# The levels of a triangular inverse: masks moved ahead of the product, copies divided between two engines

### Which function is being tuned?

```python
def step(S, inp):
    r_t, w_t, k_t, v_t, kk_t, kka_t = inp
    sa = jnp.einsum('bhvk,bhk->bhv', S, kk_t)
    S = (S * w_t[:, :, None, :]
         - sa[..., None] * kka_t[:, :, None, :]
         + v_t[..., None] * k_t[:, :, None, :])
    y_t = jnp.einsum('bhvk,bhk->bhv', S, r_t)
    return S, y_t
...
y = wkv7_scan(rh, heads(decay), kh, vh, kk, kk * ah)
y = head_group_norm(y, lnx_w, lnx_b)
bonus = (jnp.sum(rh * kh * r_k, axis=-1, keepdims=True) * vh)
y = (y + bonus.reshape(bsz, t, D_INNER)) * jax.nn.silu(g)
return y @ w_out, v_first
```

### What was edited?

The masks of the five levels are no longer applied to the low product, but by GpSimd to the scores before it, into two alternating tiles (LEVEL) that take the place of NTG's memory; the mask constant is transposed for that. What remains between the low and the up product is a copy out of PSUM: VectorE takes the first head, ScalarE the second. The second mask of MK on VectorE comes after level 0's copy. The keys' turned tile is copied by VectorE instead of ScalarE. The bonus product goes from VectorE to ScalarE (a copy out of PSUM) and GpSimd (the product). On TensorE the mixed values come before the low product of level 4, and the own-value products into the outputs come between that level's low and up product; two filling products move with them. ScalarE's load of the table for the logarithm comes after the copies of the mixed values.

```diff
     put("level_first", twice(below(1).T))
-    put("level_mask", np.concatenate([twice(below(1 << k)) for k in range(1, LVL)], 1))
+    put("level_mask", np.concatenate([twice(below(1 << k).T) for k in range(1, LVL)], 1))
     put("scan_keep", np.tile((np.arange(T) % HD != 0), (P, 1)))
...
         XK = sbt(ctx, "XK", [P, TB, 2, P])
+        ntg_at = -(-nc.sbuf_base // 32) * 32
         NTG = sbt(ctx, "NTG", [P, TB, 2, P])
+        LEVEL = [nc.alloc_sbuf_tensor_at(f"level{n}", [P, 2, TB, HD], F32, offset=ntg_at + 4 * T * n) for n in range(2)]
+        SHARED = 5
         tok = {n: sbt(ctx, f"{n}_tok", [P, TB, P]) for n in ("kd", "be", "v")}
...
                     .then_inc(S("kfac"), 1)
+            def rate(n):
                 pool.wait_ge(S("kfac"), n + 1)
...
+            def bonuses(n, p):
+                pool.wait_ge(S("bsum"), n + 1)
+                pool.wait_ge(S("vT"), n + 1)
+                apart(pool)
+                pool.tensor_tensor(bonus[:, p, :], bonus[:, p, :], vT[:, :], ALU.mult).then_inc(S("bonus"), 1)
+
+            def level(c, lv):
+                pool.wait_ge(S("la"), 2 * c + 2)
+                if lv > 1:
+                    pool.wait_ge(S("low_mm"), LV * c + lv - 1)
+                apart(pool)
+                pool.tensor_tensor(LEVEL[lv % 2][:, :, :, :], LA[:, :, :, 0, :],
+                                   over2(C["level_mask"][:, lv * HD:(lv + 1) * HD]), ALU.mult).then_inc(S("level"), 1)
+
             def step(c, p=None):
...
                 last = c == IC - 1
+                level(c, 0)
+                level(c, 1)
+                bonuses(c, q)
+                level(c, 2)
+                if last:
+                    out_halves(range(8))
+                level(c, 3)
+                level(c, 4)
                 if not last:
...
                 if last:
-                    pool.wait_ge(S("inv0"), 2 * IC)
-                    out_halves(range(10))
+                    out_halves(range(8, 10))
                 if c > 0:
                     halved("ysq", c - 1)
+                if not last:
+                    rate(c + 1)
                 if more(c):
...
             prepare(0, 0)
+            rate(0)
             read_halves(0)
...
+            def bonus_copy(n, p):
+                act.wait_ge(S("bsum_mm"), n + 1)
+                need(act, S("plus"), n - 1)
+                act.activation(bonus[:, p, :], GK[:, :], ACT.Copy).then_inc(S("bsum"), 1)
+
             def values(n):
...
+            def head_low(c, lv):
+                act.wait_ge(S("low_mm"), LV * c + lv + 1)
+                act.activation(low[:, 1, :, :], thin(X[1][:, 0:half]), ACT.Copy).then_inc(S("low1"), 1)
+
             def outputs(c):
...
                 swapped(c, 0)
+                head_low(c, 0)
                 if last:
-                    y_whole(8, 9, 10, 11, 12, 13)
+                    y_whole(8, 9, 10)
+                swapped(c, 1)
+                head_low(c, 1)
+                if last:
+                    y_whole(11, 12, 13)
                 turned(c, 0)
-                swapped(c, 1)
                 swapped(c, 2)
+                head_low(c, 2)
                 turned(c, 1)
...
                 swapped(c, 3)
+                head_low(c, 3)
                 turned(c, 2)
...
                     tanh_rate(c + 1, 1 - q)
-                turned(c, 3)
                 if last:
...
                 swapped(c, 4)
-                act.preload_act_table_set("natural_log")
+                head_low(c, 4)
                 act.wait_ge(S("mv_mm"), c + 1)
...
                     act.activation(XK[:, :, h, HD:P], thin(from_[:, 0:half]), ACT.Copy).then_inc(S("mv"), 1)
+                act.preload_act_table_set("natural_log")
                 if not last:
...
                 if not last:
+                    bonus_copy(c + 1, 1 - q)
                     values(c + 1)
...
             split(1, "k")
+            bonus_copy(0, 0)
             values(0)
...
                             pe.wait_ge(S("wlo_k"), n + 1)
-                            need(pe, S("bonus"), n)
+                            need(pe, S("bsum"), n)
                         else:
...
                 else:
-                    pe.wait_ge(S("turned"), 4 * c + k - 1)
+                    pe.wait_ge(S("turned"), 3 * c + k - 1)
                 src = (kap, vT, bet, kd)[k]
...
                 pe.wait_ge(S("inv"), inv_count(c, lv))
+                pe.wait_ge(S("level"), LV * c + lv + 1)
                 apart(pe)
...
                         for j in range(2):
-                            m = pe.matmul(X[h][rows[j ^ h], cols(b)], LA[rows[j], h, b, 0, :], inv[rows[j], h, b, :],
+                            m = pe.matmul(X[h][rows[j ^ h], cols(b)], LEVEL[lv % 2][rows[j], h, b, :], inv[rows[j], h, b, :],
                                           start=True, stop=True)
...
                 pe.wait_ge(S("low"), LV * c + lv + 1)
+                if lv < SHARED:
+                    pe.wait_ge(S("low1"), SHARED * c + lv + 1)
                 pe.wait_ge(S("swap"), 2 * ((LV + 1) * c + lv + 1))
...
                     pe.wait_ge(S("vT"), c + 1)
-                pe.wait_ge(S("turned"), 4 * c + 4)
+                pe.wait_ge(S("turned"), 3 * c + 3)
+                pe.wait_ge(S("kd_turned"), c + 1)
                 apart(pe)
...
                         if n == 0:
-                            pe.wait_ge(S("bonus"), IC)
+                            pe.wait_ge(S("bsum"), IC)
                         else:
...
                     fill(keys, 0, 3)
+                mixed_values(c)
...
                 low_products(c, 4)
-                mixed_values(c)
-                up_products(c, 4)
-                fill(keys, 0, 3)
-                if not first:
-                    variances(c - 1)
-
                 need(pe, S("ysq"), c)
...
                                   start=(b == 0), stop=False, skip_group_check=True)
-                fill(values, 2, 3)
+                up_products(c, 4)
+                fill(keys, 0, 3)
+                if not first:
+                    variances(c - 1)
+                fill(values, 4, 3)
...
                 m.then_inc(S("tkg_mm"), 1)
-                fill(values, 12, 9)
+                fill(values, 10, 9)
...
-            def bonuses(n, p):
-                dve.wait_ge(S("bsum_mm"), n + 1)
-                dve.wait_ge(S("vT"), n + 1)
-                need(dve, S("plus"), n - 1)
-                dve.tensor_tensor(bonus[:, p, :], GK[:, :], vT[:, :], ALU.mult).then_inc(S("bonus"), 1)
-
             def finished(c, p):
...
                     dve.wait_ge(S("low_mm"), LV * c + lv + 1)
-                    dve.tensor_tensor(low[:, :, :, :], heads(0), over2(C["level_mask"][:, lv * HD:(lv + 1) * HD]),
-                                      ALU.mult).then_inc(S("low"), 1)
+                    if lv < SHARED:
+                        dve.tensor_copy(low[:, 0, :, :], thin(X[0][:, 0:half])).then_inc(S("low"), 1)
+                    else:
+                        dve.tensor_copy(low[:, :, :, :], heads(0)).then_inc(S("low"), 1)
...
                 dve.wait_ge(S("mk_mm"), c + 1)
-                for h in range(2):
-                    masked(MK[:, h], ROT[h][:, :], "mk")
+                masked(MK[:, 0], ROT[0][:, :], "mk")
...
                 states(2)
+                masked(MK[:, 1], ROT[1][:, :], "mk")
                 if last:
...
                 masked_low(3)
+                dve.wait_ge(S("turn_mm"), 4 * c + 4)
+                dve.tensor_copy(tok["kd"][:, :, :], ROT[1][:, :].rearrange("p (b t) -> p b t", t=P))\
+                    .then_inc(S("kd_turned"), 1)
                 if last:
...
                         out_split(0)
-                    bonuses(c + 1, 1 - q)
...
             split(1, "k", 0, 1)
-            bonuses(0, 0)
             run(step)(dve)
...
                 state(IC - 1, 1, i)

```

### Where does the old version spend its time?

One profiled execution on the slowest core, in us unless ns is written; L12 is line 12 of the kernel. 1 busy time (PEld: TensorE's weight loads), 2 busy tenths in 40 slices (PEclk: granted clock), 3 DMA queues, 4 the chain that ended last, 5 costly groups with the idle time before them and its releaser, 6 DMA issues.

```text
span 2045.9 us, 43870 instructions
## 1 busy us (share of the span) xinstructions
PE 1886.3 (92%) x18912; PEld 1475.6 (72%) x18912; DVE 1253.5 (61%) x1787; ACT 884.2 (43%) x1368; POOL 294.1 (14%) x282
## 2 busy tenths in 40 slices
PE   4999779999999999899999999999888699999997
PEld 3677657676777767578888888887665478888885
DVE  6572168787777777544555554546557677787522
ACT  5342255646656466433222222334445354444321
POOL 3000033543535444400000000000000000000000
PEclk9999889999999999999999999999999799999998
DMA  3224311111111111143322223322110032223331
GB/s 123 78 83 139 104 42 45 42 45 41 46 30 42 45 42 39 43 151 97 103 94 94 102 93 101 96 93 73 52 42 21 21 114 98 97 93 103 91 93 64
DMA packets 51454, 154.15 MB, mean 75 GB/s; under 512 B 8512, under 2 KB 11072, under 8 KB 51264
## 3 DMA queue, kind: packets, MB, share of 16 engines
q1 hardware_dynamic: 51264, 151.35, 22.8%
HBM read 145.04 MB, written 6.29 MB: 74 GB/s over the span
## 4 chain that ended last, share of the span: by engine, by line
PE 51%; DVE 4%; ACT 1%; issue 0%; DMA 0%; DVEq 0%; ACTq 0%
PE bank L1653 15%; PE bank L1654 15%; PE bank L1652 15%; PE bank L1740 1%; PE bank L1741 1%; PE bank L1742 1%; DVE room L2364 0%; PE bank L1777 0%; DVE room L2331 0%; PE bank L1760 0%; PE bank L1821 0%; PE bank L1812 0%; PE bank L1723 0%; PE bank L1788 0%; PE bank L1785 0%
## 5 line engine op out<-in xcount | busy, mean ns | idle before, releaser
L1859 ACT ACTIVATE w_hi<-raw 128x1024 fp32r<-128x1024 f32 (+2 forms) x195 | 197.8, 1015 | 499.5 <-PE bank L1654 457.0
L1652 PE MATMUL bank<-h_hi,w_hi 128*128 128x512 f32 x896 | 349.8, 390 | 0.0
L1654 PE MATMUL bank<-h_hi,w_lo 128*128 128x512 f32 x896 | 348.6, 389 | 0.0
L1653 PE MATMUL bank<-h_lo,w_hi 128*128 128x512 f32 x896 | 348.6, 389 | 0.0
L151 DVE TENSOR_TENSOR w_lo<-raw,w_hi 128x1024 fp32r<-128x1024 f32 (+2 forms) x202 | 236.2, 1170 | 155.2 <-ACT w_hi L1859 154.7
L1652 PEld LDWEIGHTS bank<-h_hi,w_hi 128*128 128x128 f32 x896 | 168.2, 188 | 35.7 <-issue 0.7
L1653 PEld LDWEIGHTS bank<-h_lo,w_hi 128*128 128x128 f32 x896 | 168.2, 188 | 35.5 <-issue 0.7
L1654 PEld LDWEIGHTS bank<-h_hi,w_lo 128*128 128x128 f32 x896 | 168.2, 188 | 34.9
L144 PE MATMUL bank<-xg_hi,g_hi 128*128 128x512 f32 x256 | 104.4, 408 | 21.6 <-DVE g_lo L151 11.8
L814 ACT ACTIVATE swapT<-invT 64x256 f32<-64x256 f32 x192 | 79.8, 415 | 83.3 <-DVE invT L1367 41.1
L1634 POOL TENSOR_SCALAR room<-room 128x512 f32<-128x512 f32 x4 | 3.5, 884 | 696.7 <-ACT room L1928 696.7
(11 more groups left out here) (389 smaller groups left out, 4301.3 us busy)
## 6 DMA issues: line engine op xcount, KB each, us to landing
raw<-in_w_conv SPq DMA_DIRECT2D x64, 512.0 KB, 3.2
raw<-in_w_up SPq DMA_DIRECT2D x44, 512.0 KB, 3.2
raw<-in_w_out SPq DMA_DIRECT2D x32, 512.0 KB, 3.8
raw<-in_w_in SPq DMA_DIRECT2D x20, 512.0 KB, 3.2
g_raw<-in_w_g SPq DMA_DIRECT2D x16, 512.0 KB, 3.2
g_raw<-in_w_r SPq DMA_DIRECT2D x16, 512.0 KB, 3.8
w_k<-in_w_k SPq DMA_DIRECT2D x16, 512.0 KB, 4.1
w_v<-in_w_v SPq DMA_DIRECT2D x16, 512.0 KB, 3.6
```

Source lines behind the costliest of these rows:

```text
L1652: pe.matmul(to, whi, hi, start=begin, stop=False)
L1653: pe.matmul(to, whi, lo, start=False, stop=False)
L1654: last = pe.matmul(to, wlo, hi, start=False, stop=end)
L1859: act.activation(w_hi[:, g % RING, 0:width], raw[:, g % RAW, 0:width], ACT.Copy).then_inc(S("whi"), 1)
```

### What were the times without the change?

| | |
|---|---|
| median of 3 runs | 2051.74 us |
| the profiled execution, its own time | 2047.91 us |
| its span | 2045.9 us |
| TensorE products busy | 1886.3 us (92%) |
| VectorE busy | 1253.5 us (61%) |
| ScalarE busy | 884.2 us (43%) |
| GpSimd busy | 294.1 us (14%) |
| the 350 us from 250 to 600: TensorE, VectorE, ScalarE, GpSimd | 318.26, 268.62, 196.91, 146.32 us |

### What did the forecast say?

The prediction took TensorE's order of work in the recurrence (16 steps of some 36 us) as the bound. It summed 2051.7 - 19 + 16 + 8 to about 2057 to 2060, and said 2058.5 us, between 2034 and 2073.

### Faster or slower?

The edit cost 0.93% of the run time.

| | before | changed |
|---|---|---|
| median | 2049.85 us (4 runs, 2046.69 to 2052.86) | 2071.9 us (4 runs, 2066.85 to 2074.45) |
| the profiled execution, its own time | 2047.91 us | 2066.85 us |
| its span | 2045.9 us | 2065.1 us |
| TensorE, VectorE, ScalarE, GpSimd busy in the span | 1886.3, 1253.5, 884.2, 294.1 us | 1889.2, 1271.0, 913.9, 438.6 us |
| mean step of the recurrence (15 distances between the starts of the scores' masks) | 35.95 us | 36.91 us |

The ratio of changed to before is 1.0093, 95% interval 1.0071 to 1.0114: slower, by 15 to 23 us by that interval; the two medians lie 22 us apart, the two profiled executions 19 us. The steps account for 14.4 us of the 19.2 us between the two spans (15 times 0.96 us), the last step for 4.4 us, the start for -1.6 us and the dense phase for 2.0 us.

The account below looks back on a forecast made before the run.

Parts of the forecast that it names:

- slower by over 0.3%: Whole kernel: forecast 2058.5 us; chance 0.41 of slower by over 0.3%, 0.25 of within 0.3%, 0.34 of faster.
- VectorE is held for 1.0 us a step: Start of the inverse: GpSimd's level 0 mask holds VectorE's two-SBUF-operand operations, delaying the first low product 1.0 us, 16 us in all.
- The precedent in the old trace: VectorE's product into kk took 1.71 us instead of some 0.69 beside GpSimd's subtraction: held back by 1.0 us.
- The earlier copies: First three levels, low to up product: TensorE's filling products leave a shorter copy a gain of about 0.1 us each.
- The last levels gain: Last levels: moved products fill TensorE's 0.97 us wait, with level 3's half mask and bonus: 1.2 us a step, 19 us.
- ScalarE costs 5 to 11 us: Before the last swap: the 1.28 us table load meets only 0.57 us idle, costing 0.3 to 0.7 us a step.
- If VectorE won the first two operations: Start of the inverse: VectorE not held and GpSimd's mask still ready removes the 16 us, giving about 2040 us; no chance given.

### Why was the prediction right on the side and short on the size?

The main cause of the loss: GpSimd's mask of level 0 starts while VectorE builds the first inverse, and VectorE's second operation there, with two operands in SBUF, is held until GpSimd lets go. It takes 1.64 to 1.67 instead of 0.69 us in every step, on the chain that TensorE waits for. Three measurements show it. Put alone into the old kernel, with nobody reading them, the five masks raised it by 16.6 us (2066.58 against 2049.97 us; the step from 35.95 to 36.94 us, TensorE's wait for the first inverse from 2.1 to 15.7 us). With level 0 masked by VectorE and GpSimd released only behind that operation, the changed kernel fell from 2071.9 to 2059.1 us. And with all copies back on VectorE, the same removal was worth 12.6 us (2062.4 to 2049.8 us, the latter on another chip, where the old kernel took 2050.7 instead of 2050.0 us).

The second cause is ScalarE's half of the copies: without it the changed kernel fell by 9.5 us with the hold in place (to 2062.4 us), and by 9.3 us with the hold removed (2059.1 to 2049.8 us). With both removed the kernel ran at 1.000 times the old one (0.998 to 1.002), so the two make up the whole loss, and they add, to within that interval of 4 us either way.

Point by point, what the prediction said:

- *Slower, 2058.5 us, between 2034 and 2073 us, slower by over 0.3% at 0.41.* Measured 2071.9 us against 2049.85, slower by 0.93% (the ratio's estimate): the right side, only 1.1 us inside a range of 39 us, with about three times the loss that was forecast (22 us between the medians, against 7 us). The terms as written, 2051.7 - 19 + 16 + 8, give 2056.7 us; the forecast was set 1.8 us above them.
- *VectorE is held for 1.0 us a step, 16 us.* Right in place and size: 0.98 us longer in the trace, the first low product 0.98 us later, 16.6 us by the masks alone; taken out of the changed kernel it was worth 12.8 us. The precedent in the old trace, a product of the same shape beside a GpSimd subtraction, was the right row to price it from.
- *The earlier copies bring about 0.1 us a level in the first three levels.* Not more, rather nothing: in level 0 the copy ends at 609.82 and the up product starts at 610.39, right behind the last filling product, and in levels 1 and 2 of that step too the filling products run on past the copy.
- *The last levels gain: 19 us in all.* TensorE's waits for the levels' copies and inverse did fall by 19.4 us (15.3 + 10.0 to 3.7 + 2.2 us from 275 to 812 us). In time it was no gain: with the half copies taken off ScalarE, 10.8 us of these waits came back, and the kernel was 9.5 us faster all the same.
- *ScalarE costs 5 to 11 us, through the table load before the last swap.* This is the term that was mis-sized, and put on the wrong work: TensorE's waits for ScalarE grew by 23.0 us. Its wait for the swap did rise by 9.2 us, from 0.8 to 10.0 us. But with the half copies off ScalarE and the table load in its new place, ScalarE stood idle before that swap in all 15 steps (0.36 to 1.25 us), so the table load alone does not delay it. What was put at nothing is the half copies. That of level 3 stands ahead of the turned tile and the two tanh on ScalarE's list; it takes 0.39 us, and ScalarE stands idle for 0.57 us before it, until the low product is done, so what follows comes 0.94 us later. The key sums (TensorE's products that sum the keys' squares by head) wait for the second tanh, and the products of level 4 stand behind the key sums in TensorE's list: 13.8 us of waiting in 15 steps, none before. The half copies' price over their own gain was 9.3 to 9.5 us.
- *If VectorE won the first two operations, about 2040 us.* It won the first and lost the second. Even with neither held (and level 0's mask back on VectorE), the kernel came to 2059.1 us, because of ScalarE's half copies; without these too it came to 2049.8 us. So what the moved products and the bonus save was too small to be measured, beside the 0.2% of the interval.

The last step took 4.4 us longer in the trace. GpSimd's mask of level 3 waits there behind eight subtractions of the output projection (10.82 us), and TensorE waits for some of these. No run tried it alone; with both causes removed 1.9 us of the 4.4 remained in the trace of that kernel. Nor was each of the other moved parts (bonus, products, keys' tile, table load) tried alone: together they came to no difference that can be measured.

The Trainium skill, GPSIMD Engine Reference, section Key points, says that GpSimd shares its SBUF interfaces with VectorE and contends with VectorE's instructions that have two SBUF inputs. The trace agrees and gives the size: such an instruction took 1.67 us beside a mask and 0.69 us without.

### What carries over to other kernels?

Before moving elementwise work to an idle GpSimd, look at what VectorE does at that moment: if it has operations with two SBUF operands on the critical chain, release GpSimd behind them. Look in the old trace for a place where the two engines already meet, and price the move from there. And work that takes 0.3 us from one engine's path and puts 0.4 us on another engine's list is priced by what it has to wait for there and by what stands behind it on that list (0.57 us idle and 0.39 us of copy, in front of a tanh that TensorE needs), not by how busy that engine is on average (ScalarE: 44% here).

### What did the runs show of the hardware?

Which instructions of VectorE were held beside GpSimd's masks can be read off the changed kernel's rows. Two with two SBUF operands were: the second operation on the inverse (1.67 instead of 0.69 us) and the split of the value weights (1.40 instead of 0.68 us). Those with one operand in PSUM were not: MK's mask took 0.65 us across the end of GpSimd's pair of masks. Nor was the transpose, with its single operand: 0.71 us beside the same pair. GpSimd is held as well: its two masks took 3.40 us together, where one alone takes 1.28 us. By the rows it came in between two VectorE operations of which the second waits for the first: the first ran its usual 0.69 us, the second was held, so the order of issue did not protect it.

ScalarE's table load took 1.28 us, and the next function started 0.02 us behind it.
